# The running sum of a 31-tap convolution in PSUM instead of SBUF, in a hybrid decoder step

**Trace summary.** One profiled execution on the slowest core, in us unless ns is written; L12 is line 12 of the kernel. 1 busy time (PEld: TensorE's weight loads), 2 busy tenths in 40 slices (PEclk: granted clock), 3 DMA queues, 4 the chain that ended last, 5 costly groups with the idle time before them and its releaser, 6 DMA issues. The chain is left out here.

```text
span 1646.7 us, 22019 instructions; the slowest of 8 cores (1634.8 to 1646.7 us)
## 1 busy us (share of the span) xinstructions
PE 1479.2 (90%) x9289; PEld 1411.7 (86%) x9289; DVE 717.3 (44%) x968; ACT 391.8 (24%) x627; POOL 551.8 (34%) x251
## 2 busy tenths in 40 slices
PE   5999775599987999999999999999998968887997
PEld 5999775489987999999999999999997756647996
DVE  4299999951367413223132231332327454212112
ACT  6233321153344121211212112011124223211001
POOL 5359993234163423414324143141343310000000
PEclk9999987799999999999999999999999978999998
DMA  5111011003020211201112011120120056008870
GB/s 160 52 39 39 26 39 39 13 1 105 1 58 11 61 39 39 77 27 52 47 41 67 27 52 52 39 64 26 52 64 14 0 172 209 24 24 284 279 259 14
DMA packets 119903, 110.69 MB, mean 67 GB/s; under 512 B 6968, under 2 KB 110229, under 8 KB 119421
## 3 DMA queue, kind: packets, MB, share of 16 engines
q1 hardware_dynamic: 119373, 104.02, 20.7%
q0 software_dynamic: 432, 5.24, 1.0%
HBM read 107.26 MB, written 1.99 MB: 66 GB/s over the span
## 5 line engine op out<-in xcount | busy, mean ns | idle before, releaser
L310 POOL TENSOR_TENSOR w_lo<-w_raw,w_hi 128x1024 fp32r<-128x1024 f32 x82 | 211.0, 2575 | 569.0 <-ACT w_hi L305 568.9
L822 DVE SCALAR_TENSOR_TENSOR summed<-a_prompt,params,summed 128x1024 f32<-128x1024 f32 x96 | 214.7, 2237 | 3.3
L63 PE MATMUL proj<-operand_hi,w_hi 128*128 128x344 f32 (+1 forms) x480 | 160.5, 334 | 42.7 <-POOL w_lo L310 23.2
L63 PE MATMUL gate_bank<-operand_hi,w_hi 128*128 128x344 f32 (+1 forms) x560 | 180.2, 322 | 13.8 <-PEq L325 4.7
L64 PE MATMUL gate_bank<-operand_lo,w_hi 128*128 128x344 f32 (+1 forms) x560 | 180.2, 322 | 0.0
L65 PE MATMUL gate_bank<-operand_hi,w_lo 128*128 128x344 f32 (+1 forms) x560 | 179.7, 321 | 0.0
L63 PE MATMUL up_bank<-operand_hi,w_hi 128*128 128x344 f32 (+1 forms) x536 | 171.6, 320 | 3.0 <-DVE operand_lo L237 3.0
L64 PE MATMUL up_bank<-operand_lo,w_hi 128*128 128x344 f32 (+1 forms) x536 | 171.3, 320 | 0.0
L65 PE MATMUL up_bank<-operand_hi,w_lo 128*128 128x344 f32 (+1 forms) x536 | 170.9, 319 | 0.0
L64 PE MATMUL proj<-operand_lo,w_hi 128*128 128x344 f32 (+1 forms) x480 | 158.6, 330 | 0.0
L65 PE MATMUL proj<-operand_hi,w_lo 128*128 128x344 f32 (+1 forms) x480 | 157.7, 328 | 0.0
(11 more groups left out here) (367 smaller groups left out, 3029.1 us busy)
## 6 DMA issues: line engine op xcount, KB each, us to landing
w_raw<-in_w_ffn_gate SPq DMA_DIRECT2D x22, 512.0 KB, 3.9
w_raw<-in_w_ffn_up SPq DMA_DIRECT2D x22, 512.0 KB, 3.9
w_raw<-in_w_ffn_down SPq DMA_DIRECT2D x22, 512.0 KB, 3.5
w_gate<-in_w_ffn_gate SPq DMA_DIRECT2D x11, 1024.0 KB, 6.2
w_up<-in_w_ffn_up SPq DMA_DIRECT2D x11, 1024.0 KB, 9.0
w_down<-in_w_ffn_down SPq DMA_DIRECT2D x11, 1024.0 KB, 11.7
w_raw<-in_w_in_conv SPq DMA_DIRECT2D x20, 512.0 KB, 3.9
token_rows<-in_x_prompt SPq DMA_DIRECT2D x8, 512.0 KB, 7.2
```

Source lines behind the costliest of these rows:

```text
L63: pe.matmul(out, w_hi(k), x_hi(k), start=(k == 0), stop=False)
L310: pool.tensor_tensor(self.c.w_lo[s][:], self.c.raw[r][:], self.c.w_hi[s][:].bitcast(F32), ALU.subtract).then_inc(self.lo_set, 1)
L822: dve.scalar_tensor_tensor(out=out, in0=apad[:, i, w:w + SEQ], scalar=wcol, in1=out, op0=ALU.mult, op1=ALU.add).then_inc(tap, 1)
```

**Timings so far.**

| what | value |
| --- | --- |
| time, median of 3 runs | 1662.27 us |
| span of the profiled execution (slowest core) | 1646.7 us |
| its own cores, from the shortest to the longest | 1634.8 to 1646.7 us |
| TensorE busy, of the span | 1479.2 us (90%) |
| a tap on VectorE, shortest, median and longest of the 96 | 1274, 1424 and 3442 ns |
| VectorE busy, of the span | 717.3 us (44%) |
| GpSimd busy, of the span | 551.8 us (34%) |
| TensorE busy in 150 to 200, 200 to 250, 250 to 300, 300 to 350 us | 38.84, 38.57, 29.94, 32.87 us |
| VectorE busy in the same stretches | 49.40, 49.40, 49.22, 37.84 us |
| GpSimd busy in the same stretches | 49.14, 49.12, 18.05, 5.58 us |
| granted TensorE clock in the same stretches | 0.93, 0.86, 0.83, 0.76 |

**Task.**

```python
def causal_dwconv(xpad, w):
    return lax.conv_general_dilated(
        xpad, w[:, None, :].astype(xpad.dtype), window_strides=(1,), padding="VALID",
        dimension_numbers=("NWC", "WIO", "NWC"), feature_group_count=xpad.shape[-1])
...
def conv_mixer(h, state_a, state_b, w_in, wa, ba, lng, lnb, wb, w_out):
    u = h @ w_in
    a_val, a_gate, b_gate, c_gate, b_in = jnp.split(
        u, [D_CONV_A, 2 * D_CONV_A, 2 * D_CONV_A + D_CONV_B, 2 * D_CONV_A + 2 * D_CONV_B], axis=-1)
    glu = a_val * jax.nn.sigmoid(a_gate)
    apad = jnp.concatenate([state_a.astype(glu.dtype), glu], axis=1)
    a = jax.nn.silu(layernorm(causal_dwconv(apad, wa) + ba, lng, lnb))
    z = c_gate * b_in
    zpad = jnp.concatenate([state_b.astype(z.dtype), z], axis=1)
    b = b_gate * causal_dwconv(zpad, wb)
    out = jnp.concatenate([a, b], axis=-1) @ w_out
```

**Patch.** Six projection banks are declared with 512 columns instead of 344. The two banks of the totals become one PSUM tile `tap_sum` of 1024 columns, and the totals are views of its two halves. VectorE writes every tap of a chunk but the last to `tap_sum`, and reads the sum from there; the last tap writes to `mix` in SBUF as before. The first VectorE tap of chunks 1 to 3 reads the early sum from `mix`, and waits for the last tap of the chunk before, which read the same banks.

```diff
-        bank = [[ps(f"proj{j}{g}", [P, GW]) for g in range(GROUPS)] for j in range(2)]
-        total, total2 = ps("ln_total", [P, GW]), ps("ln_total2", [P, GW])
+        bank = [[ps(f"proj{j}{g}", [P, 512]) for g in range(GROUPS)] for j in range(2)]
+        tap_sum = ps("tap_sum", [P, SEQ])
+        total, total2 = tap_sum[:, 0:GW], tap_sum[:, SEQ // 2:SEQ // 2 + GW]
...
             def convolve(i, stop=TAPS_A, start=0):
-                out = mix[:, i, 0:SEQ]
                 dve.wait_ge(glu_done, 2 * i + 2)
                 for w in range(max(start, EARLY_TAPS[i]), stop):
                     wcol = c.param[:, PARAM_ROWS + w * CC + i:PARAM_ROWS + w * CC + i + 1]
+                    out = mix[:, i, 0:SEQ] if w == TAPS_A - 1 else tap_sum[:]
+                    if i and w == EARLY_TAPS[i]:
+
+                        dve.wait_ge(tap, taps_by_dve(i, w))
                     if w == 0:
                         dve.tensor_scalar(out, apad[:, i, w:w + SEQ], wcol, c.param[:, ROW_BIAS_A + i:ROW_BIAS_A + i + 1], ALU.mult, ALU.add).then_inc(tap, 1)
                         continue
                     if w == EARLY_TAPS[i]:
 
                         dve.wait_ge(early_added, early_adds(i, w - 1) + 1)
+                        before = mix[:, i, 0:SEQ]
                     else:
                         dve.wait_ge(tap, taps_by_dve(i, w))
-                    dve.scalar_tensor_tensor(out=out, in0=apad[:, i, w:w + SEQ], scalar=wcol, in1=out, op0=ALU.mult, op1=ALU.add).then_inc(tap, 1)
+                        before = tap_sum[:]
+                    dve.scalar_tensor_tensor(out=out, in0=apad[:, i, w:w + SEQ], scalar=wcol, in1=before, op0=ALU.mult, op1=ALU.add).then_inc(tap, 1)
```

**Outcome.** The kernel now needs 4.1% less time.

The changed kernel took 1591.62 us, the median of 4 runs (1575.84 to 1748.72), against 1662.27 us stated above. Run beside the kernel before on one chip, it took 0.9585 of its time, 95% interval 0.9536 to 0.9634, about 69 us less (0.0415 x 1662.27). One run of the changed kernel (1748.72 us), in which a whole die had a granted clock of about 0.80, is left out of the ratio; the other three took 1575.84, 1591.19 and 1592.04 us.

The account below looks back on a forecast made before the run. Up to about 315 us VectorE's serial taps were taken to pace the stage, and TensorE what follows. Some 53 us of TensorE waits and 5 us of clock gave 1662 - 58 = 1604 us, 8 times in 10 between 1580 and 1635.

Parts of the forecast that it names:

- the mechanism: VectorE's taps up to about 315 us: with the running sum a PSUM operand, VectorE and GpSimd stop waiting for each other.
- A tap near 1.3 us: VectorE's 1024-column taps: with the sum in PSUM each stays near 1.3 us beside GpSimd, against 2.237 us on average.
- The saving on VectorE: VectorE's tap chain: some 93 taps save 0.93 us each, about 86 us.
- About 1 us off each early add and weight split of GpSimd: GpSimd, same stage: early adds and weight splits save about 1 us each.
- The way in which it could have failed: VectorE's taps: writing PSUM and reading it back at once lifts a tap to 2.2 us; time stays about 1660 us.
- No more than the waits of TensorE can be won: TensorE in this stage: it can't use all 86 us; of 59 us of waits some 53 us go.
- relief on both engines: Tap stage: VectorE's taps and GpSimd's adds and splits shorten; TensorE's 23.2 us of weight-split waits count among the gains.
- The clock, the term that was mis-sized: Between 150 and 350 us: about 5 us more from a clock granted at 0.76 to 0.93 of full speed.
- Behind the stage nothing changed: After the tap stage: what follows is TensorE-bound and only starts sooner.

**Why the prediction was right.**

The forecast was 1604 us, range 1580 to 1635, faster. Measured were 1591.62 us and a ratio of 0.9585 (0.9536 to 0.9634). The direction and the mechanism held; the forecast of 58 us saved was 11 us short of the 69 that the ratio gives.

**Main cause.** VectorE's tap, a multiply-add of a shifted tile onto the running sum, had both tensor inputs in SBUF. Such an instruction and a GpSimd instruction that reads SBUF didn't overlap: near 210 us four taps and three adds took turns at 3.3 us each. With the sum read from PSUM, a tap takes 1.290 us beside a working GpSimd. VectorE's 96 taps fell from 214.7 to 127.9 us (114.8 + 5.1 + 8.0), and the layer norm's totals, which wait for the last of them, let TensorE go on without a gap. Two kernels that don't carry the sum on, so that a tap can read one memory and write the other, tell which side matters: with the sum only read from PSUM, and the results written to SBUF, the kernel took 0.9551 of the time before; with it only written there, 1.0000, at a mean tap of 2239 ns. And with the sum in SBUF but GpSimd's 24 adds cut to one column (their products are left out of the sum) VectorE's taps fell to 169.1 us and the kernel to 0.9705: it is GpSimd's work beside them that costs the taps, not the memory of the sum by itself. The Trainium skill states the rule in "SBUF — State Buffer", section "Who interferes with whom": a VectorE instruction with two SBUF inputs contends with a GpSimd instruction that reads SBUF; one with at most one SBUF input, outside the modes that take both ports, doesn't. By that rule the read-only kernel is fast and the write-only one isn't; both runs agree.

**A tap near 1.3 us.** It was said to follow "by the same rate" from a 344-column addition with one PSUM operand that ran inside a GpSimd instruction in 0.51 us. The figure was right, 1.290 us, but the rate doesn't give it: 0.51 x 1024 / 344 is 1.52 us, with which 93 taps would save 67 us and not 86. What fits is the shortest tap in SBUF, 1.274 us. The saving on VectorE was forecast as 86 us and measured as 86.8.

**About 1 us off each early add and weight split of GpSimd.** Too large: in the stage an add fell from 3.144 to 2.522 us and a split from 3.098 to 2.583 us. The sum of the forecast didn't use this term.

**The way in which it could have failed** was a penalty for writing PSUM and reading it back at once. There is next to none: 1290 ns against 1281 ns when the tap writes to SBUF, and 1285 ns (the median) for a tap wholly in SBUF with GpSimd's adds cut.

**No more than the waits of TensorE can be won.** Right, and the term was a little small: 53 of 59 us were expected to go. TensorE's three waits (23.2 for weight splits, 18.0 for the totals, 17.8 for the reader of a bank) went entirely. What became of VectorE's 86.8 us can be followed on the slowest cores: the last tap is done and the chunks are added from 251.41 us instead of 314.39, 63.0 us sooner. The remaining 24 us went to three places. VectorE waits 8.9 us for GpSimd's sample products and 2.9 us for an early add. The 4-column steps of the short convolution, which still have all their operands in SBUF, now run beside a busier GpSimd and take 11.1 us together instead of 2.6. The gate multiplies there take 12.4 instead of 8.0 us. Part of this goes with the low clock that the slowest core after had (below): core 2, at a clock of 1.00 from 80 to 250 us, adds the chunks from 241.60 us, 72.8 us sooner than before, waits 5.1 us for the sample products and not at all for the early add. And there is slack at last: on the slowest core VectorE then waits 7.8 us for TensorE to reach the totals, where before TensorE waited 18.0 us for VectorE.

**Which engine's relief paid.** The prediction counted 23.2 us of waits for GpSimd's weight splits as one of the gains and named relief on both engines. When VectorE got 93 instructions of 0.92 us in PSUM on top of its fast taps, so that only GpSimd kept its relief, the time was back at 0.9942 of before: the weight-split wait fell to 7.4 us and the two waits for VectorE grew from 35.8 to 51.2 us. So GpSimd's relief by itself was worth at most that 0.6%, part of it from a chain that still ended 4.2 us sooner than before, and not the 23.2 us; the length of VectorE's chain up to the totals set the end of the stage, and the waits add up only because the chain became short enough for all of them.

**The clock, the term that was mis-sized.** 5 us more were expected from a higher granted clock between 150 and 350 us, where it had been 0.93, 0.86, 0.83 and 0.76 in steps of 50 us. Low stretches stood behind the waits: after one of 6.24 us a 344-column matmul took 0.49 us for some 4 us before it was back at 0.32, and up to the totals the kernel before had five such stretches, where the kernel after has none on its cores at full clock. On core 0 the clock in the same work is now 0.97 to 1.00, and its last projection bank is emptied at 286.17 us instead of 362.28, 76.1 us sooner: 59 us of waits and about 17 us at a better rate (the projection's matmuls there are busy for 462.1 us instead of 476.7). On the slowest core of that execution (6) a clock of 0.81 from 50 to about 200 us took this back: its last bank comes 56.1 us sooner than on the slowest core before (307.92 against 364.05). The whole span shows the same, 81.8 us less on core 0 and 56.5 us less from slowest core to slowest core. The time is that of the slowest core, and in this execution (1592.04 us) six of the eight cores had a stretch near 0.81 somewhere; in the run of 1575.84 us every core had a mean clock of at least 0.969.

**Behind the stage nothing changed**, as forecast. Core 0 gained 76.1 us up to the end of the stage and 81.8 us in all, so no wait of later stages took the gain back.

**What to carry to other kernels.**

Where VectorE and GpSimd are both "busy" for a whole stage, look at the spread of one instruction form. Times that fall on two levels, the upper one nearly the sum of both engines' free instructions, mean that they take turns, and here one SBUF input moved to PSUM ended it, with the output in either memory. Here the levels were 1.3 and 3.3 us, against 1.3 and 2.4 us for a free tap and a free add. The gain is bounded by the waits of the engine that sets the end, with what its clock gives back when they go, and waits behind two different engines can be one chain: lengthen one engine artificially before counting both.

**What the runs showed of the hardware.**

- For an instruction with two tensor inputs the destination makes no difference: with two SBUF inputs and a PSUM output the 92 taps took 2239 ns on average, with two SBUF inputs and an SBUF output the same 2237.
- An instruction with one tensor input can be held up too, when it goes from SBUF to SBUF. The first tap of the first chunk, which multiplies one tile and adds a bias, took 2.775 us beside GpSimd with its output in SBUF, and 1.349 us with it in PSUM; a 4-column multiply took up to 2.37 instead of 0.22 us. The Trainium skill, "SBUF — State Buffer", "Who interferes with whom", says that such single-source instructions can enter a mode that takes both ports and then contend; the 0.75 us of a free 1024-column SBUF multiply, against about 1.3 us for a tap, agree.
